# A hybrid decoder trunk on eight cores: places of three steps in a written order, the tiling of the input to the feed-forward, and window copies in 128-row pieces

## The chip, the cores and the metric

The kernel runs on one Trainium2 chip (trn2), on 8 cores at once, with no exchange between them. The metric is the device time in microseconds of the slowest core. Each core has TensorE (PE, matrix products), VectorE (DVE), ScalarE (ACT), GpSimd (POOL) and SyncE (SP, which here only issues transfers); each engine works through its own instructions in order, and semaphores tie the engines together.

## The reference

One inference step of one decoder layer, for 1024 prompt positions and 8 sequences of 8 new positions each with 4096 past ones. All data are fp32.

```python
h = rmsnorm(x, mix_pre_norm); qa, ka, va, qb, kb, vb, ga, gb = project(h, w_in, pos)  # rotary on a quarter
oa = diff_finish(diff_attn(qa, ka, va, lam), ...)   # softmax(q1 k1) - lam * softmax(q2 k2), 8 heads
ob = combine_groups(dilated attention of 3 groups, windows 128/512/2048, dilation 1/4/16, 4 heads)
m = sigmoid(ga) * oa + sigmoid(gb) * (ob @ w_b_up)
x = x + rmsnorm(m @ w_out, mix_post_norm)
u = rmsnorm(x, ffn_pre_norm) @ w_gu
x = x + rmsnorm((silu(u[:FFN]) * u[FFN:]) @ w_down, ffn_post_norm)
new_buf = jnp.stack([kc[:, t:], vc[:, t:]], axis=2)  # per window: old rows without the first 8, then 8 new ones
```

The sample's attention reads its past keys and values from a paged pool through a page table. The outputs are both x, all new keys and values, and the shifted window buffers.

## The kernel before

**Split.** Each core owns 128 prompt tokens and one sample sequence (8 tokens): OWN = 136 columns. Keys and values of all 1024 prompt tokens are computed on every core (KT = 8 tiles of the model dimension); queries, gates, merge and feed-forward only for the own 136.

**First stage, `prompt`.** Its work is a list of steps that `prompt_schedule` writes out. TensorE, ScalarE and VectorE each walk this one list and do their share of each step, so a step's place in the list sets its place on every engine. Steps are tuples (kind, n, i). ("k", s, i) and ("v", s, i) are key and value products of section s; their weights are split into a high and a low fp32r part, and each product is a sum of three, 24 matrix products in all (L1000, L1020). ScalarE copies their results out of PSUM (L1286 into p_kT, L1307 into p_val). Products alternate between two banks, so a product waits for the copy of the one before the last. ("pair", n, 0) scores two heads, n and n + 1, of the dilated groups; ("exp", n, 0) is ScalarE's exp of one (L1331, two operations), ("combine", n, 0) VectorE's denominator, ("turn_a", n, g) transposes up to four probability blocks on TensorE (L1073) with a copy by ScalarE into p_aT (L1322), and ("values", n, 0) multiplies them with the values (L1082); a unit below BH = 4 has nine blocks, so its third turning has one. Turnings and values share two banks in the same way. d_score, d_turn and d_values are the sample's attention over two pages each (L1099, L1105, L1118).

**The split of weights.** While the last product of a section's keys or values runs, ScalarE makes the high part of the next weights in four slices (L1223) and VectorE the low part (L1414); slice by slice they wait until TensorE is done with the old ones. On both engines this stands ahead of their other share of that step.

**Transfers.** SP issues the weight loads in a fixed order, each waiting until its home is free. POOL issues page loads (L902): 32 of them, each of two halves of 512 KB, into two buffers; load l waits until the product that used load l - 2 is done. Behind a load it issues one piece of the window copies (L909, `SHIFTS`, HBM to HBM), from load SHIFT_AFTER (counted from 0) on, until all pieces are issued.

**Second stage, `merge_and_ffn`.** Weights come in a ring of eight units of 512 KB. Products of 136 columns: eight groups up, eight out (L1907), then a mean of squares, IDLE idle products (L1912), and the feed-forward's groups. The first LEAD of those run tile by tile with h2 as VectorE makes it (L1921, over QUARTERS of two tiles; multiplication L2059, addition L2062), the others one after another (L1927); an fp32 product of 128 by 128 with 136 columns is two passes of TensorE, 0.23 us. Behind group 3 stands the mean of the new x (L1933). Its squares come from `add_normed` (L2031, L2034), ScalarE (L1977) and `add_squares` (L2005). After the down products (L1943) the last mean, root and reciprocal lead to `add_normed` by halves, and SP stores each half of y (L1869).

Of the kernel before, what the change touches and what calls it, by code (L numbers as in the profile page):

```python
# [14 lines left out]
ALU = mybir.AluOpType  # L15
# [8 lines left out]
P = 128  # L24
D = 1024
KT = D // P
# [3 lines left out]
OWN = P + DEC_T  # L30
# [4 lines left out]
AH, BH = 8, 4  # L35
BW = BH * E
WIN, DIL = (128, 512, 2048), (1, 4, 16)
NG = len(DIL)
# [171 lines left out]
def prompt_schedule():  # L210
# [148 lines left out]
    def second_units_later(steps):  # L359

        kinds = [step[0] if step[0] in ("q", "k", "v", "gate") else None for step in steps]
        out, held = [], []
# [14 lines left out]
        out.remove(first)  # L377
        out.insert(out.index(("k", NG, 2)) + 1, first)
        return out

# [39 lines left out]

SHIFT_ROWS = 256
SHIFTS = [(g, at, min(SHIFT_ROWS, w - DEC_T - at)) for g, w in enumerate(WIN) for at in range(0, w - DEC_T, SHIFT_ROWS)]
SHIFT_AFTER = 10
OPENING = 16
# [1361 lines left out]
def merge_and_ffn(nc, d, sb, ps, sem, keep, s_y_out, block):  # L1786
# [3 lines left out]
    with ctx:  # L1790
# [8 lines left out]
        rstd = [sb(ctx, f"m_rstd{i}", [P, OWN]) for i in range(3)]  # L1799
        h2 = sb(ctx, "m_h2", [P, KT, OWN])  # L1800
# [6 lines left out]
        y_gained = sb(ctx, "m_y_gained", [P, KT, OWN])  # L1807
# [33 lines left out]
        HALVES = (slice(0, KT // 2), slice(KT // 2, KT))  # L1841
        QUARTERS = [slice(k, k + 2) for k in range(0, KT, 2)]
        LEAD, IDLE = 2, 10

# [17 lines left out]
        @block.sync  # L1862
        def _(sp):
            for u in range(U_GATE + RING, N_UNITS):
                sp.wait_ge(s_y, used(u - RING))
                sp.dma_start(ring[slot_of(u)][:, :], d["w_own"][u, :, :]).then_inc(s_w[slot_of(u)], 16)
            for j, half in enumerate(HALVES):
                sp.wait_ge(s_x1, 2 + j + 1)
                sp.dma_start(d["y"][:, half, :], x[:, half, :]).then_inc(s_y_out, 16)  # L1869

        @block.tensor
        def _(pe):
# [41 lines left out]
            for g in range(LEAD):  # L1914
                lead.append((group(G_GU + g), weights()))
                unit += 1
            for q, pair in enumerate(QUARTERS):
                pe.wait_ge(s_h2, q + 1)
                for out, w in lead:
                    for k in range(pair.start, pair.stop):  # L1920
                        mm = nc.tensor.matmul(out, w[:, k * P:(k + 1) * P], h2[:, k, :], start=(k == 0), stop=(k == KT - 1))  # L1921
                    if q == len(QUARTERS) - 1:
                        mm.then_inc(s_y, 1)
# [69 lines left out]
        def _(dve):  # L1993
# [30 lines left out]

            def add_normed(i, outputs, then):

                nonlocal norms
                dve.wait_ge(s_ea, outputs)
                for j, half in enumerate(HALVES):
                    r = rstd[i][:, :].unsqueeze(1).broadcast_to([P, KT // 2, OWN])  # L2030
                    nc.vector.tensor_tensor(y[:, half, :], y[:, half, :], r, ALU.mult).then_inc(s_n, 1)  # L2031
                    norms += 1
                    dve.wait_ge(s_n, norms)
                    nc.vector.tensor_tensor(x[:, half, :], x[:, half, :], y[:, half, :], ALU.add).then_inc(s_x1, 1)  # L2034
                    then(j, half)

# [19 lines left out]
            dve.wait_ge(s_yg, OUTS)  # L2056
            for half in QUARTERS:
                r = rstd[0][:, :].unsqueeze(1).broadcast_to([P, 2, OWN])
                nc.vector.tensor_tensor(y_gained[:, half, :], y_gained[:, half, :], r, ALU.mult).then_inc(s_n, 1)  # L2059
                norms += 1  # L2060
                dve.wait_ge(s_n, norms)
                nc.vector.tensor_tensor(h2[:, half, :], y_gained[:, half, :], x_gained[:, half, :], ALU.add).then_inc(s_h2, 1)  # L2062
            add_normed(0, OUTS, lambda j, half: None)
            add_squares(1, OUTS + 2)
# [19 lines left out]
            invert(2)  # L2084
            add_normed(2, OUTS + DOWNS, lambda j, half: None)
            dve.wait_ge(s_x1, 4)
# [155 lines left out]
```

## Time and profile before

| | us |
|---|---|
| three runs: lowest, median, highest | 590.58, 591.1, 631.29 |
| the profiled execution | 590.98 |
| its slowest core, first to last instruction | 589.2 |
| the other cores | 585.3 to 587.1 |
| TensorE busy in the 589.2 | 570.3 (97%) |
| VectorE, ScalarE, GpSimd busy | 273.0, 198.2, 91.1 |
| moved from and to memory | 123.21 MB, mean 209 GB/s |

The highest run belongs to a disturbed execution. The profile is of the slowest core. In its groups, out<-in are the program's names, L is the line of the kernel before, and "idle before" is time in which that engine did nothing ahead of the instruction, with what ended it. PEld is TensorE's weight load, which overlaps its products. Products are pipelined, so one lasts longer than the distance between two.

### The profile page before, as it was taken

What the parts mean: (1) busy time and instruction counts of PE and PEld (TensorE: products, weight loads), DVE (VectorE), ACT (ScalarE), POOL (GpSimd) and SP (SyncE); (2) the same over time, 40 slices, a digit from 0 to 9 for tenths busy, and PEclk for the clock granted to TensorE, in tenths of its full rate; (3) what the DMA queues carried; (4) which work ended last, traced back from release to release, by engine and by line L of the source; (5) the groups of instructions that cost most, each with busy time, mean ns of one, the idle gap of its engine ahead of it and who ended that gap; (6) DMA issues with size and microseconds to landing.
All of it is one profiled execution on the core that took longest, in us unless ns stands there. A gap on an engine that the chain in (4) does not pass through costs nothing.

```text
span 589.2 us, 11717 instructions; the slowest of 8 cores (585.3 to 589.2 us)
## 1 busy us (share of the span) xinstructions
PE 570.3 (97%) x4761; PEld 520.7 (88%) x4761; DVE 273.0 (46%) x700; ACT 198.2 (34%) x454; POOL 91.1 (15%) x116
## 2 busy tenths in 40 slices
PE   7899999899999999999999999999999999999994
PEld 7899989798897978988898888988889999999994
DVE  2686996504552345642574344654561722221002
ACT  3885334423423333342244333334344200001111
POOL 3800220211221333232122221000000000000000
PEclk8999999989999999999999999999999999999999
DMA  8999526642637748685645534069977688888970
GB/s 221 296 321 296 139 72 189 219 144 72 226 95 254 228 127 252 226 254 163 204 154 194 184 132 145 30 207 332 303 215 258 202 277 283 292 276 280 313 253 38
DMA packets 35221, 123.21 MB, mean 209 GB/s; under 512 B 6000, under 2 KB 10000, under 8 KB 32176
## 3 DMA queue, kind: packets, MB, share of 16 engines
q1 hardware_dynamic: 25344, 83.30, 42.8%
q0 software_dynamic: 9824, 39.17, 21.3%
q8 instruction: 38, 0.62, 0.4%
q14 instruction: 15, 0.12, 0.1%
HBM read 119.94 MB, written 7.96 MB: 217 GB/s over the span
## 4 chain that ended last, share of the span: by engine, by line
PE 90%; DMA 2%; ACT 2%; DVE 2%; POOL 2%; issue 1%; SPq 1%; ACTq 0%; DVEq 0%
PE p_z L1020 21%; PE p_z L1000 17%; PE m_b L1927 13%; PE m_b L1943 7%; PE p_z L1131 5%; PE p_z L990 4%; PE p_t L1082 4%; PE p_z L1118 3%; PE p_scores L1045 3%; PE m_b L1907 2%; DMA p_prob<-xT 2%; PE p_z L1099 2%; PE p_t L1073 2%; PE p_z L1014 1%; POOL xg L871 1%
## 5 line engine op out<-in xcount | busy, mean ns | idle before, releaser
L1020 PE MATMUL p_z<-p_whi,h_hi 128*128 128x256 f32 x328 | 95.4, 291 | 0.6 <-ACT p_val L1307 0.5
L1020 PE MATMUL p_z<-p_wlo,h_hi 128*128 128x256 f32 x328 | 92.1, 281 | 0.0
L1020 PE MATMUL p_z<-p_whi,h_lo 128*128 128x256 f32 x328 | 91.9, 280 | 0.0
L1927 PE MATMUL m_b<-m_h,ring 128*128 128x136 f32 x672 | 78.2, 279 | 0.0
L1927 PEld LDWEIGHTS m_b<-m_h,ring 128*128 128x128 f32 x672 | 78.0, 190 | 0.0
L1000 PE MATMUL p_z<-h_hi,p_whi 128*128 128x344 f32 (+1 forms) x224 | 73.5, 328 | 2.0 <-ACT p_kT L1286 2.0
L1000 PE MATMUL p_z<-h_lo,p_whi 128*128 128x344 f32 (+1 forms) x224 | 71.1, 317 | 0.0
L1000 PE MATMUL p_z<-h_hi,p_wlo 128*128 128x344 f32 (+1 forms) x224 | 71.0, 317 | 0.0
L1020 PEld LDWEIGHTS p_z<-p_whi,h_hi 128*128 128x128 f32 x328 | 61.8, 188 | 10.0 <-issue 6.2
L1020 PEld LDWEIGHTS p_z<-p_wlo,h_hi 128*128 128x128 f32 x328 | 61.8, 188 | 0.0
L1020 PEld LDWEIGHTS p_z<-p_whi,h_lo 128*128 128x128 f32 x328 | 61.7, 188 | 0.0
L902 POOL DMA_INDIRECT p_pages<-cache_k,p_rows x32 | 31.4, 981 | 142.7 <-PE p_z L1099 125.4
L1000 PEld LDWEIGHTS p_z<-h_hi,p_whi 128*128 128x128 f32 x224 | 42.7, 191 | 7.1 <-ACT p_kT L1286 3.7
L902 POOL DMA_INDIRECT p_pages<-cache_v,p_rows x32 | 30.5, 952 | 84.2 <-PE p_z L1118 46.6
L1000 PEld LDWEIGHTS p_z<-h_hi,p_wlo 128*128 128x128 f32 x224 | 42.7, 191 | 0.0
L1000 PEld LDWEIGHTS p_z<-h_lo,p_whi 128*128 128x128 f32 x224 | 42.6, 190 | 0.0
L1943 PE MATMUL m_b<-m_hid,ring 128*128 128x136 f32 x352 | 40.9, 279 | 0.0
L1943 PEld LDWEIGHTS m_b<-m_hid,ring 128*128 128x128 f32 x352 | 40.8, 190 | 0.0
L1286 ACT ACTIVATE p_kT<-p_z 128x344 f32<-128x344 f32 (+1 forms) x28 | 12.4, 444 | 60.2 <-PE p_z L1000 60.2
L1307 ACT ACTIVATE p_val<-p_z,p_rstd 128x256 f32<-128x256 f32 x37 | 17.4, 472 | 43.4 <-PE p_z L1020 43.4
L1414 DVE TENSOR_TENSOR p_wlo<-p_raw,p_whi 128x512 fp32r<-128x512 f32 x36 | 24.5, 690 | 12.6 <-ACT p_whi L1223 11.6
L1983 ACT ACTIVATE m_silu<-m_gate 128x136 f32<-128x136 f32 x22 | 7.0, 317 | 64.3 <-DVE m_gate L2071 64.2
(313 smaller groups left out, 914.4 us busy)
## 6 DMA issues: line engine op xcount, KB each, us to landing
ring<-w_own SPq DMA_DIRECT2D x90, 512.0 KB, 4.9
p_raw<-w_sections SPq DMA_DIRECT2D x13, 1024.0 KB
old_win_sample<-state_win POOLq DMA_DIRECT2D x8, 512.0 KB
p_kT<-w_sections SPq DMA_DIRECT2D x3, 1024.0 KB, 11.8
p_pages<-xT SPq DMA_DIRECT2D x4, 516.0 KB, 14.1
p_prob<-w_sections SPq DMA_DIRECT2D x2, 1024.0 KB, 6.9
p_pages<-w_sections SPq DMA_DIRECT2D x2, 1024.0 KB, 8.3
p_raw<-w_own SPq DMA_DIRECT2D x4, 512.0 KB, 4.0
```

What stands on the lines that cost most here:

```text
L902: pool.indirect_dma_start(pages[l % RING_A][:, j, :], None, src[:, :], bass.IndirectOffsetOnAxis(rows[:, g:g + 1], 0)).then_inc(s_page[l % ...
L990: mm = nc.tensor.matmul(z[:, 0:OWN], raw(l)[:, k, i * P:(i + 1) * P], xg[:, k, 0:OWN], start=(k == 0), stop=(k == KT - 1))
L1000: mm = nc.tensor.matmul(z[:, 0:cols.stop - cols.start], a[:, k, half * P:(half + 1) * P], b[:, k, cols], start=(k == 0 and part_ == 0), st ...
L1020: mm = nc.tensor.matmul(z[:, 0:CW], a[:, k, tok], b[:, k, :], start=(k == 0 and part_ == 0), stop=(k == KT - 1 and part_ == 2))
L1045: mm = nc.tensor.matmul(scores[:, c, b * P:(b + 4) * P], qT[half, h, 0:P], key_tiles(NG + h // 2, h % 2, half, b, 4), start=True, stop=True)
L1082: mm = nc.tensor.matmul(t[:, 0, :], aT[:, b, :], val[buf][:, at, half * P:(half + 1) * P], start=(b == 0), stop=(b == blocks_of(n) - 1))
L1118: mm = nc.tensor.matmul(z[32 * q:32 * q + 32, 0:256], d_pT[:, b, 32 * q:32 * q + 32], v, start=(b == 0), stop=(b == blocks - 1))
L1131: mm = nc.tensor.matmul(z[:, 0:OWN], w[:, k * P:(k + 1) * P], h_own[:, k, 0:OWN], start=(k == 0), stop=(k == KT - 1))
L1307: nc.scalar.activation(val[buf][:, at, :], z[:, 0:CW], ACT.Copy, scale=rstd_of(tiles_of(n)[i])).then_inc(s_evac, 1)
L1414: nc.vector.tensor_tensor(w_lo[:, ks, :], raw(l)[:, ks, :], w_hi[:, ks, :].bitcast(F32), ALU.subtract).then_inc(s_wlo, 1)
L1927: mm = nc.tensor.matmul(out, w[:, k * P:(k + 1) * P], h2[:, k, :], start=(k == 0), stop=(k == KT - 1))
L1943: mm = nc.tensor.matmul(out, w[:, k * P:(k + 1) * P], hid[:, f, :], start=(f == 0), stop=(f == FB - 1))
```

## The change

Two steps move in the list: ("exp", 1, 0) from ahead of ("k", 3, 1) to right behind it, and ("turn_a", 3, 2) from behind ("v", 3, 7) to right behind ("d_values", 3, 0), which is ahead of it. The window copies go in 21 pieces of up to 128 rows (256 KB) in place of 11 of up to 256, and begin after page load 7 (l = 6) in place of 11. In the second stage h2 is made and used in steps of 1, 1, 2, 2 and 2 tiles in place of four of two; three groups lead in place of two; 9 idle products in place of 10; and the last `add_normed` and the stores of y go in three quarters and one quarter in place of halves. The first `add_normed` keeps its halves.

```diff
--- before.py
+++ after.py
@@ -376,6 +376,9 @@
         first = ("turn_a", 0, 0)
         out.remove(first)
         out.insert(out.index(("k", NG, 2)) + 1, first)
+        for step, ahead in ((("exp", 1, 0), ("k", NG, 1)), (("turn_a", BH - 1, 2), ("d_values", BH - 1, 0))):
+            out.remove(step)
+            out.insert(out.index(ahead) + 1, step)
         return out
 
     def squares(first, last):
@@ -418,9 +421,9 @@
     return 16 * ((unit - AHEAD) // RING + 1)
 
 
-SHIFT_ROWS = 256
+SHIFT_ROWS = 128
 SHIFTS = [(g, at, min(SHIFT_ROWS, w - DEC_T - at)) for g, w in enumerate(WIN) for at in range(0, w - DEC_T, SHIFT_ROWS)]
-SHIFT_AFTER = 10
+SHIFT_AFTER = 6
 OPENING = 16
 
 
@@ -1839,8 +1842,9 @@
         G_DOWN = G_GU + GUS
         N_UNITS = U_GATE + U_UP + U_OUT + U_GU + U_DOWN
         HALVES = (slice(0, KT // 2), slice(KT // 2, KT))
-        QUARTERS = [slice(k, k + 2) for k in range(0, KT, 2)]
-        LEAD, IDLE = 2, 10
+        STEPS = [slice(0, 1), slice(1, 2)] + [slice(k, k + 2) for k in range(2, KT, 2)]
+        PARTS_OUT = (slice(0, 3 * KT // 4), slice(3 * KT // 4, KT))
+        LEAD, IDLE = 3, 9
 
         def product(g):
 
@@ -1864,7 +1868,7 @@
             for u in range(U_GATE + RING, N_UNITS):
                 sp.wait_ge(s_y, used(u - RING))
                 sp.dma_start(ring[slot_of(u)][:, :], d["w_own"][u, :, :]).then_inc(s_w[slot_of(u)], 16)
-            for j, half in enumerate(HALVES):
+            for j, half in enumerate(PARTS_OUT):
                 sp.wait_ge(s_x1, 2 + j + 1)
                 sp.dma_start(d["y"][:, half, :], x[:, half, :]).then_inc(s_y_out, 16)
 
@@ -1914,12 +1918,12 @@
             for g in range(LEAD):
                 lead.append((group(G_GU + g), weights()))
                 unit += 1
-            for q, pair in enumerate(QUARTERS):
+            for q, pair in enumerate(STEPS):
                 pe.wait_ge(s_h2, q + 1)
                 for out, w in lead:
                     for k in range(pair.start, pair.stop):
                         mm = nc.tensor.matmul(out, w[:, k * P:(k + 1) * P], h2[:, k, :], start=(k == 0), stop=(k == KT - 1))
-                    if q == len(QUARTERS) - 1:
+                    if q == len(STEPS) - 1:
                         mm.then_inc(s_y, 1)
             for g in range(LEAD, GUS):
                 out, w = group(G_GU + g), weights()
@@ -2022,17 +2026,16 @@
                     else:
                         ins.then_inc(s_tot, 1)
 
-            def add_normed(i, outputs, then):
+            def add_normed(i, outputs, parts_of_sum):
 
                 nonlocal norms
                 dve.wait_ge(s_ea, outputs)
-                for j, half in enumerate(HALVES):
-                    r = rstd[i][:, :].unsqueeze(1).broadcast_to([P, KT // 2, OWN])
+                for half in parts_of_sum:
+                    r = rstd[i][:, :].unsqueeze(1).broadcast_to([P, half.stop - half.start, OWN])
                     nc.vector.tensor_tensor(y[:, half, :], y[:, half, :], r, ALU.mult).then_inc(s_n, 1)
                     norms += 1
                     dve.wait_ge(s_n, norms)
                     nc.vector.tensor_tensor(x[:, half, :], x[:, half, :], y[:, half, :], ALU.add).then_inc(s_x1, 1)
-                    then(j, half)
 
 
             nc.vector.tensor_tensor(gain_of_both[:, :], gains[:, POST_MIX, :], gains[:, PRE_FFN, :], ALU.mult).then_inc(s_both, 1)
@@ -2054,13 +2057,13 @@
             invert(0)
 
             dve.wait_ge(s_yg, OUTS)
-            for half in QUARTERS:
-                r = rstd[0][:, :].unsqueeze(1).broadcast_to([P, 2, OWN])
-                nc.vector.tensor_tensor(y_gained[:, half, :], y_gained[:, half, :], r, ALU.mult).then_inc(s_n, 1)
+            for step in STEPS:
+                r = rstd[0][:, :].unsqueeze(1).broadcast_to([P, step.stop - step.start, OWN])
+                nc.vector.tensor_tensor(y_gained[:, step, :], y_gained[:, step, :], r, ALU.mult).then_inc(s_n, 1)
                 norms += 1
                 dve.wait_ge(s_n, norms)
-                nc.vector.tensor_tensor(h2[:, half, :], y_gained[:, half, :], x_gained[:, half, :], ALU.add).then_inc(s_h2, 1)
-            add_normed(0, OUTS, lambda j, half: None)
+                nc.vector.tensor_tensor(h2[:, step, :], y_gained[:, step, :], x_gained[:, step, :], ALU.add).then_inc(s_h2, 1)
+            add_normed(0, OUTS, HALVES)
             add_squares(1, OUTS + 2)
             invert(1)
             for f in range(FB):
@@ -2082,7 +2085,7 @@
                 dve.sem_inc(s_hid, 1)
             add_as_they_come(2, OUTS + 2)
             invert(2)
-            add_normed(2, OUTS + DOWNS, lambda j, half: None)
+            add_normed(2, OUTS + DOWNS, PARTS_OUT)
             dve.wait_ge(s_x1, 4)
```

## Rows read from the trace of the kernel before

**Rows 1.** the page: GB/s of 40 slices, and shares of the chain that ended last

```profile
GB/s 221 296 321 296 139 72 189 219 144 72 226 95 254 228 127 252 226 254 163 204 154 194 184 132 145 30 207 332 303 215 258 202 277 283 292 276 280 313 253 38
...
PE 90%; DMA 2%; ACT 2%; DVE 2%; POOL 2%; issue 1%; SPq 1%; ACTq 0%; DVEq 0%
```

**Rows 2.** waits of TensorE: us in total, times, longest us

```profile
PE p_z L1000 <- ACT p_kT L1286: 2.0, 1, 2.0
PE p_t L1082 <- ACT p_aT L1322: 1.5, 1, 1.5
```

**Rows 3.** cores: span and mean granted clock of TensorE

```profile
core 3: 589.2 us, clock 0.992
...
core 6: 587.1 us, clock 0.994
```

**Rows 4.** timeline, core 3: start us, us, engine, line, operation, [idle before <-releaser]

```profile
115.91 1.13 ACT L1331 ACTIVATE p_prob<-p_prob,p_st 128x1024 f32<-128x1024 f32 x1
...
117.42 0.43 ACT L1286 ACTIVATE p_kT<-p_z 128x344 f32<-128x344 f32 x1
...
117.91 0.43 PE L1000 MATMUL p_z<-h_hi,p_whi 128*128 128x344 f32 x1 [1.96 <-ACT p_kT L1286]
```

**Rows 5.** windows, core 3: stretch, its us, TensorE busy (count), clock, DMA share, GB/s

```profile
120.00:124.00 4.00, 4.00 (x22) 0.68 0.30 112
...
180.00:184.00 4.00, 2.54 (x22) 1.00 0.57 158
```

**Rows 6.** timeline of TensorE: the third turning on core 3, then core 6

```profile
124.63 0.33 PE L1073 MATMUL p_t<-ident,p_oA 128*128 128x128 f32 x1 [0.25 <-ACT p_aT L1322]
...
117.54 0.43 PE L1000 MATMUL p_z<-h_hi,p_whi 128*128 128x344 f32 x1 [1.73 <-ACT p_kT L1286]
...
122.71 0.33 PE L1073 MATMUL p_t<-ident,p_oA 128*128 128x128 f32 x1 [0.25 <-ACT p_aT L1322]
```

**Rows 7.** timeline, core 3, around unit 3's last turning and values

```profile
178.79 0.38 ACT L1367 ACTIVATE p_dval<-p_z 128x256 f32<-128x256 f32 x1 [0.26 <-PE p_z L1118]
...
180.39 3.03 DVE L1414 TENSOR_TENSOR p_wlo<-p_raw,p_whi 128x512 fp32r<-128x512 f32 x4 [0.57 <-ACT p_whi L1223]
...
182.96 0.27 ACT L1322 ACTIVATE p_aT<-p_t 128x128 f32<-128x128 f32 x1
...
183.33 2.25 PE L1082 MATMUL p_t<-p_val,p_aT 128*128 128x128 f32 x18 [1.46 <-ACT p_aT L1322]
```

**Rows 8.** timeline, core 3, from the reciprocal to the mean of group 3

```profile
456.98 0.44 DVE L2059 TENSOR_TENSOR m_y_gained<-m_y_gained,m_rstd 128x272 f32<-128x272 f32 x1
...
458.04 3.94 PE L1921 MATMUL m_b<-m_h,ring 128*128 128x136 f32 x32 [0.32 <-DVE m_h L2062]
...
463.90 1.20 DVE L2005 TENSOR_TENSOR m_sq<-m_sq 128x544 f32<-128x544 f32 x2 [0.72 <-ACT m_sq L1977]
465.42 0.54 PEld L1933 LDWEIGHTS m_mean<-m_sq,ones 128*128 128x128 f32 x4
```

**Rows 9.** groups of instructions: count, busy us, mean ns, idle before

```profile
L2071 DVE TENSOR_TENSOR m_gate<-m_b,m_rstd 128x136 f32<-128x136 f32 x22 | 6.6, 300 | 27.3 <-PE m_b L1927 26.7 <-DVE m_hid L2079 0.4
```

**Rows 10.** timeline, core 3, an addition of the closing norm

```profile
584.18 0.73 DVE L2034 TENSOR_TENSOR x_own<-x_own,m_y 128x544 f32<-128x544 f32 x1
```

**Rows 11.** transfers: issuing engine, count, KB each, us to landing

```profile
p_kT<-w_sections SPq DMA_DIRECT2D x3, 1024.0 KB, 11.8
...
y<-x_own SPq DMA_DIRECT2D x2, 272.0 KB, 2.1
...
x_own<-xT SPq DMA_DIRECT2D x1, 512.0 KB, 16.5
```

**Rows 12.** timeline of core 3: a page load, its use, and a shift

```profile
164.52 0.94 POOL L902 DMA_INDIRECT p_pages<-cache_v,p_rows  x1 [5.72 <-PE p_z L1118]
...
177.65 1.07 PE L1118 MATMUL p_z<-p_pages,p_dkeep 128*32 128x256 f32 x16
...
181.17 0.56 POOL L909 DMA_DIRECT2D old_win_sample<-state_win  x1
```


## The prediction

> **What bounds the kernel.** I read the page first, then the waits of TensorE, then the stretches that the change touches in the timeline. TensorE is the bound: the chain of work that ended last is 90% TensorE [rows 1], so a microsecond counts only if it is taken from a gap or a slow stretch of TensorE, or from the tail behind its last product. The waits of TensorE are short and few. Two of the three longest lie at lines that the change touches: 2.0 us at a key product (L1000) behind ScalarE's copy into p_kT, and 1.5 us at the values of a unit (L1082) behind ScalarE's copy into p_aT [rows 2]. The page's time is that of the slowest core, core 3 with 589.2 us; core 6, the next, has 587.1 [rows 3]. The reader should ask why core 3 is 2.1 us behind, since the change may remove just that.
>
> **Second unit's exp behind a key copy.** ScalarE works in the order of the list. Today it does exp 0, exp 1, and only then copies ("k", 3, 1) out of PSUM. TensorE is done with d_score 1 at 115.95 (117.91 less the idle time) and needs that copy before ("k", 3, 2), as only two product banks exist. The second unit's exp starts at 115.91, the copy at 117.42, and TensorE resumes at 117.91: 0.49 us after the copy began, and 1.96 us idle [rows 4]. In the changed order the copy takes exp 1's place at 115.91, so TensorE resumes near 115.91 + 0.49 = 116.40. That is 1.51 us earlier; 0.45 us of the gap stays. Exp 1 then runs beside ("k", 3, 2) and ends about 0.43 us later than now, some 117.9. Behind it on ScalarE wait d_score 1's exp and the copy of ("k", 3, 2), which isn't produced before 120; on VectorE its next reader is combine 1, three key products away. So the delay is covered by about 2 us of a key product; without that cover it would cost 0.43 us.
>
> The gap has a second price on core 3. After it the granted clock falls: between 120 and 124 us the mean is 0.68, so most of that stretch was granted 1.2 GHz in place of 2.4 [rows 5]. From the end of the gap to the third turning of unit 0, core 3 takes 124.63 - 117.91 = 6.72 us, while core 6, which has the same gap (1.73 us) and keeps its clock, takes 122.71 - 117.54 = 5.17 us [rows 4, 6]. The slow clock costs core 3 1.55 us. No other core shows this fall. A remaining gap of 0.45 us is far below the 1.96 us ahead of the fall, core 6's gap of 1.73 us was followed by none, nor was core 3's own second one of 1.46 us, where the clock from 180 to 184 is 1.00 [rows 5]; so I take the fall as gone, with 0 as the other bound. The Trainium skill says the same from its side ("TensorE: Matmul & The Clock Gate", section "What's actually happening": the throttled state is the default and activity releases it); the trace agrees in direction only, since core 6 had nearly the same gap and no fall.
>
> **The last turning.** Unit 3's third turning has one block. Now it stands behind ("v", 3, 7); its two passes follow that product, and its copy waits on ScalarE behind four slices of the weight split and the copy of ("v", 3, 7), until 182.96. The unit's values start at 183.33 after 1.46 us idle [rows 7]. Moved ahead of ("v", 3, 7), the passes follow d_values 3 (about 178.65) and the copy (0.27 us) fits into ScalarE's free time between its copy of d_values, which ends at 179.17, and the first split slice at 179.73: the spare time, 179.73 - 179.17, is 0.56 us [rows 7]. If it weren't there, the split would slip by 0.27 us, with most of a value product as cover. The passes cost the same 0.2 us in the new place. The values then start as soon as ("v", 3, 7) is through, at 183.33 - 1.46 = 181.87: 1.46 us earlier. They take 2.25 us, so ("k", 4, 0) begins at about 184.1; the last slice of its low weights is made by 183.42 (180.39 + 3.03), so no new wait appears there. SP's loads stay in their order; they only follow TensorE.
>
> **Merge input (h2), LEAD and IDLE.** After the reciprocal VectorE now makes two tiles at once: 0.44 us for the multiplication from 456.98 and as much for the addition, and TensorE starts at 458.04 [rows 8]. Operations of one tile (136 columns) take 0.30 us [rows 9]. The first tile of h2 is ready 2 x 0.14 = 0.28 us earlier, TensorE starts at 457.76, and with IDLE 9 its filler ends one product (0.23 us) earlier, so that it isn't late. With three leading groups a one-tile step is 3 x 0.23 = 0.70 us of products, against about 0.55 us that VectorE needs for the next tile, so TensorE is not starved; the third group supplies this cover. But two more operations cost VectorE 2 x (2 x 0.30 - 0.44) = 0.32 us at most before add_normed, and from add_normed hangs the folded sum of squares, done at 465.10, which TensorE wants after group 3. TensorE gets there at 465.42 now [rows 8]. After the change it gets there at 465.14 and finds the sum at about 465.4. The 0.28 us won at the front is waited for again. I count 0; bounds 0.1 lost and 0.28 won.
>
> **The end.** add_normed in 3/4 and 1/4 makes four operations of the same total: by 0.44 us for 272 columns and 0.73 for 544 [rows 8, 10] an operation costs 0.16 us plus 1.03 ns a column, hence 1.00 + 1.00 + 0.44 + 0.44 against 4 x 0.73, no change. Only the last store shrinks, from 272 to 136 KB, which lands 2.1 us after issue now [rows 11]. At some 320 GB/s, as in this core's fullest slices [rows 1], 136 KB less are 0.4 us; the first store, now 408 KB and issued 0.5 us later, may still hold it up. I take 0.2, bounds 0 and 0.4.
>
> **The shifts.** The same bytes move, 21 times up to 256 KB instead of 11 times up to 512, after page loads 7 to 27 rather than 11 to 21. Each costs POOL 0.56 us of issuing [rows 12], so ten more are 5.6 us, always behind both halves of its own page load, on an engine that then waits for TensorE. What they could harm is the next page load. In the stretch with shifts the tightest one that I found has its halves issued from 164.52 and is used at 177.65, 13.1 us later [rows 12]. The slowest group of 1 MB weight loads, in the crowded opening, lands in 11.8 us in the median [rows 11]. That fits, so I take 0. The lower bound is 0 too: TensorE shows no wait on a transfer that finer pieces could shorten.
>
> The Trainium skill speaks against smaller transfers ("DMA: Bandwidth & Descriptors", section "Anatomy of one DMA — SWDGE (gpsimd) path": about 2.0 us fixed per transfer plus its bytes at 436 GB/s). By that rule ten more transfers are an estimated 20 us more of queue time, which leaves the sum alone unless a page load runs late. For the last store the rule gives an estimated 2.6 us for 272 KB where the trace has 2.1, and 2.3 us for half, a gain of 0.3 where I take 0.2.
>
> **The sum.** Gap 1.51 + clock 1.55 + turning 1.46 + front 0 + end 0.2 + shifts 0 = 4.72 us off core 3: 589.2 - 4.7 = 584.5. Core 6, without the fall of the clock, loses 3.2 and comes to 583.9, so core 3 or one like it still sets the time. The profiled execution took 590.98 us, 1.8 above its span; the median of the runs, 591.1, is the same within 0.1. So 584.5 + 1.8 = 586.3, and the prediction is 586.3 us, 0.8% less.
>
> **Rivals.**
> The clock falls anyway. One core in eight fell, so chance has a part in it; also the products just ahead (d_score, 32 columns wide) fill little of the array, whatever the gap. Against it: the gap shrinks to under a quarter. Time: 586.3 + 1.55 = 587.9. Chance 0.13.
> The values don't come forward. If ("k", 4, 0) or the values met a new release just where the old one was (the split's last slice, the bank of a turning), the 1.46 us would come back: 587.8. For it: the split's last slice ends at 183.42, within 0.7 us of where it is needed if the key product wanted it at once. Against it: that slice holds the last two of eight k, wanted 2.8 us into the product. With smaller losses of this kind, in the moves or in the opening's transfers: chance 0.10.
> Page loads come late behind the shifts (slower than before). A load of 512 KB amid full queues took 16.5 us [rows 11]. Were that so in the shifts' stretch, the second half of the tightest load, issued 1.2 us after the first, would land 16.5 + 1.2 - 13.1 = 4.6 us late; at two such loads TensorE would lose 9.2 us, net 586.3 + 9.2 = 595.5. It decides from 4.7 us of waiting in all. Against it: from 150 to 320 us (slices 11 to 22 of 40) the core moves 95 to 254 GB/s, where it has reached over 320 [rows 1], and the next load of a page waits for TensorE, not for room. Chance 0.05. The page's fixed share per transfer, if it held the queue, would work through this mechanism.
> That the shifts bring nothing is part of the forecast.
>
> **How the numbers follow.** Forecast 0.72, clock 0.13, values 0.10, late pages 0.05. The likeliest case alone spans 585.5 to 587.0 (unknown terms of the front and the end, and 0.5 us between undisturbed runs). Up to the two rivals at 587.9 and some spread, and down to the case in which the front's 0.28 and the end's 0.4 are won too on a quick run, the range is 584.9 to 588.6. A difference of 2% (12 us) is about what a measurement of this kernel can tell from no change; no sum of terms here reaches it on the fast side. Faster by over 2%: 0.01; within 2%: 0.97; slower by over 2%: 0.02, a part of the late pages.
>
> **What would show it.** Right: the idle time before ("k", 3, 2) is near 0.45 us, and the clock near 120 us is 1.00 on all cores; L1082 waits for no copy into p_aT, and unit 3's values follow their value product; h2's first product starts some 0.3 us earlier relative to the reciprocal, and a short wait for m_sq appears before the mean of group 3. Wrong: a clock under 1.00 after the shortened gap, TensorE idle ahead of L1099 or L1118 between 155 and 330 us, or a wait at ("k", 4, 0). The prediction fails by more than its range if the slowest core's opening, which is bound by transfers, shifts by more than 2 us.

## The result and the profile after

| | before | after |
|---|---|---|
| median of seven runs each, us | 591.51 | 587.38 |
| lowest and highest | 590.58, 631.29 | 586.88, 606.21 |
| the profiled execution | 590.98 | 586.88 |
| its slowest core | core 3, 589.2 | core 5, 585.1 |

The ratio is 0.9941, with a 95% interval of 0.9918 to 0.9963, so the changed kernel takes about 3.5 us less (2.2 to 4.9); the medians differ by 4.1. In some executions part of the cores run for long at a lowered clock (the highest run of each kernel here, and most runs of e1 to e8): the ratios leave these executions out, and of them only the other cores, called undisturbed below, are read for spans and stretches. Predicted were 4.7 us less and 586.3 us. A second comparison of the same kernel on another chip (e9 below) gave 0.9927 [0.9898, 0.9956].

The first view is the list of cores, as in [rows 3]. The slowest is another one now.

```profile
core 3: 584.2 us, clock 0.995
...
core 5: 585.1 us, clock 0.991
core 6: 582.2 us, clock 0.994
```

Core 3 lost 5.0 us, core 6 lost 4.9, and the total lost 4.1. Such differences mix the change with what else varies from one execution to the next. So I read every core by stretches between landmarks that both kernels have: the first product of a line, or the last reciprocal. Within a stretch all eight cores agree to 0.3 us, except where the table says so.

| stretch on TensorE, us | before | after | e3: without both moves |
|---|---|---|---|
| first d_score to first d_values | 15.5 (core 3: 17.3) | 14.0 | 15.5 (core 3: 17.3) |
| first d_values to first gate product | 263.5 to 263.7 | 262.0 | 263.6 (core 0: 266.1, core 1: 264.3) |
| first up product to first product of h2 | 24.0 | 23.7 | 23.7 |
| from there to the mean of group 3 | 7.5 | 7.7 | 7.7 |
| from there to the first down product | 74.6 | 74.7 | 74.7 |
| first down product to the last reciprocal | 42.3 | 42.2 | 42.2 |
| last reciprocal to the end | 6.8 | 6.7 | 6.7 |

The first two rows hold nearly all of it: 1.5 + 1.55 = 3.05 us on each core. They belong to the two steps that the diff moves in the list (two, not the three of the title). The next three give 0.3 and take back 0.3. The rows of the waits of TensorE say the same, after the change on core 5. The 2.0 us of [rows 2] are 0.2, and the wait at the values of a unit (now L1085) isn't in the list any more. (Columns: engine, line and what it waited for; us in total, times, longest.)

```profile
PE p_z L1023 <- ACT p_val L1310: 0.5, 3, 0.2
PE p_t L1076 <- ACT p_aT L1325: 0.5, 2, 0.3
PE m_b L1925 <- DVE m_h L2065: 0.3, 1, 0.3
PE p_z L1003 <- ACT p_kT L1289: 0.2, 1, 0.2
```

The timeline of core 5 around the key product answers to [rows 4]. The copy into p_kT runs first, TensorE resumes 0.49 us after it began, and the second unit's exp (117.11) lies beside the product.

```profile
116.38 0.39 ACT L1334 ACTIVATE p_oA<-p_oA,p_st 128x128 f32<-128x128 f32 x1
...
116.77 0.43 ACT L1289 ACTIVATE p_kT<-p_z 128x344 f32<-128x344 f32 x1
...
117.11 1.14 ACT L1334 ACTIVATE p_prob<-p_prob,p_st 128x1024 f32<-128x1024 f32 x1
...
117.26 0.42 PE L1003 MATMUL p_z<-h_hi,p_whi 128*128 128x344 f32 x1 [0.21 <-ACT p_kT L1289]
```

The idle time there is 0.21 or 0.22 us on six cores, 0.37 on core 2 and 0.42 on core 3. The clock that [rows 5] had at 0.68 is 1.00 in the same stretch (windows of core 5: stretch, its us, TensorE busy, clock, DMA share, GB/s):

```profile
116.00:120.00 4.00, 3.79 (x34) 1.00 0.23 47
120.00:124.00 4.00, 3.75 (x36) 1.00 0.60 221
180.00:184.00 4.00, 4.00 (x32) 1.00 1.02 293
```

For the last turning, the timeline of core 5 answers to [rows 7]:

```profile
176.45 0.33 PE L1076 MATMUL p_t<-ident,p_oA 128*128 128x128 f32 x1
...
176.86 0.27 ACT L1325 ACTIVATE p_aT<-p_t 128x128 f32<-128x128 f32 x1
...
177.57 2.78 ACT L1226 ACTIVATE p_whi<-p_raw 128x512 fp32r<-128x512 f32 x4 [0.43 <-PE p_z L1023]
```

The turning stands ahead of the value product, its copy is through 0.44 us before the split begins, and ScalarE then waits for TensorE (0.43 us), not the reverse. In the window from 180 to 184 us TensorE is busy for 4.00 of 4.00 us, where it was busy for 2.54.

In the second stage, the timeline of core 5 answers to [rows 8]. The filler now ends 0.26 us ahead of the first tile of h2, three groups lead, and the sum of squares is late by 0.21 us:

```profile
453.80 5.80 PE L1925 MATMUL m_b<-m_h,ring 128*128 128x136 f32 x48 [0.26 <-DVE m_h L2065]
...
460.20 1.21 DVE L2009 TENSOR_TENSOR m_sq<-m_sq 128x544 f32<-128x544 f32 x2 [0.72 <-ACT m_sq L1981]
461.46 0.53 PEld L1937 LDWEIGHTS m_mean<-m_sq,ones 128*128 128x128 f32 x4 [0.21 <-DVE m_sq L2009]
```

At the end, add_normed makes operations of 1.01, 1.01, 0.43 and 0.44 us (same timeline, beside [rows 10]); the sum had 1.00 + 1.00 + 0.44 + 0.44. The two stores land 2.4 and 2.0 us after issue, where the two of [rows 11] took 2.1.

```profile
579.45 1.01 DVE L2035 TENSOR_TENSOR m_y<-m_y,m_rstd 128x816 f32<-128x816 f32 x1
580.49 1.01 DVE L2038 TENSOR_TENSOR x_own<-x_own,m_y 128x816 f32<-128x816 f32 x1
581.42 0.43 DVE L2035 TENSOR_TENSOR m_y<-m_y,m_rstd 128x272 f32<-128x272 f32 x1
```

And the page's chain of work that ended last, beside [rows 1]: TensorE's share rose from 90% to 93%.

```profile
PE 93%; DMA 2%; DVE 2%; ACT 2%; issue 1%; SPq 0%; DVEq 0%; ACTq 0%
```

### The profile page after: what moved, and what is told of

It reads as the page before. It is cut to its first block, busy times and chain, and to the rows that moved or that the text cites. A ratio compares the mean times of both kernels' runs of the same rounds, so it can differ in the third digit from the quotient of the medians.

```text
span 585.1 us, 11725 instructions; the slowest of 8 cores (582.2 to 585.1 us)
## 1 busy us (share of the span) xinstructions
PE 569.4 (97%) x4759; PEld 519.6 (89%) x4759; DVE 273.7 (47%) x702; ACT 198.2 (34%) x454; POOL 96.3 (16%) x126
## 4 chain that ended last, share of the span: by engine, by line
PE 93%; DMA 2%; DVE 2%; ACT 2%; issue 1%; SPq 0%; DVEq 0%; ACTq 0%
PE p_z L1023 21%; PE p_z L1003 18%; PE m_b L1931 13%; PE m_b L1947 7%; PE p_z L1134 5%; PE p_z L993 4%; PE p_t L1085 4%; PE p_z L1121 3%; PE p_scores L1048 3%; PE m_b L1911 2%; PE p_scores L934 2%; DMA p_prob<-xT 2%; PE p_z L1102 2%; PE p_t L1076 2%; PE p_z L1017 1%; PE m_b L1925 1%
## 5 line engine op out<-in xcount | busy, mean ns | idle before, releaser
L1931 PE MATMUL m_b<-m_h,ring 128*128 128x136 f32 x656 | 76.3, 279 | 0.0
L1931 PEld LDWEIGHTS m_b<-m_h,ring 128*128 128x128 f32 x656 | 76.1, 190 | 0.0
```

## The experiments

Diffs are against the kernel before or the changed kernel, as said. Three kinds of reading are used: the time against the kernel before, the stretches of single cores, and the spans of all undisturbed cores over all runs of a kernel.

### e1 and e2: each move alone

```diff
+        for step, ahead in ((("exp", 1, 0), ("k", NG, 1)),):                                  # e1, in before
+        for step, ahead in ((("turn_a", BH - 1, 2), ("d_values", BH - 1, 0)),):               # e2, in before
+            out.remove(step)
+            out.insert(out.index(ahead) + 1, step)
```

> The kernel before with ('exp', 1, 0) alone moved behind the key copy. My theory (two prices of the gap): on every core the stretch from the first d_score (L1102) to the first d_values (L1121) goes from 15.5 to 14.0 us, and no core shows a fall of the granted clock near 120 us. Rest of each core unchanged. Time 1.5 us less by the gap alone; how much more depends on how often the slowest core had the fall: by my sum 3.0 us less. Rival A (the clock falls anyway): at least one core shows a clock under 1.00 near 120 us and a stretch of 15.5 or more. Rival B (the slowest core is set by the opening, so the fall of the clock was worth little): each core 1.5 us less and the time 1.5 us less.

> The kernel before with ('turn_a', 3, 2) alone moved ahead of ('v', 3, 7). Theory: the stretch from the first d_values to the first gate goes from 263.5 to 262.0 us on every core, TensorE has no wait for p_aT at L1082, the first stretch stays at 15.5 us; time 1.5 us less. Rival (values don't come forward): a new wait at ('k', 4, 0) and 263.5 us as before.

With the exp moved alone, the first stretch is 14.0 us and the second stays at 263.5 (cores 4 to 7). With the turning alone, the second is 262.0 on all eight cores and the first stays at 15.5 or 15.6 on six of them. Each wait goes with its own move: on core 4 of e1 the waits of TensorE are

```profile
PE p_t L1085 <- ACT p_aT L1325: 1.2, 1, 1.2
PE p_z L1003 <- ACT p_kT L1289: 0.2, 1, 0.2
```

The median span of undisturbed cores is 587.0 for the kernel before beside them, 585.6 in e1 and 585.7 in e2: 1.4 and 1.3 us less, each close to its stretch. The ratios of the totals, 0.9951 [0.9853, 1.0048] and 0.9941 [0.9725, 1.0157], say nothing of this size. In e2, where the long gap is kept, the clock falls on the other two, 1 and 5, whose first stretch is 17.25 and 17.05 us, and core 1 (587.3 us) is the slowest of that execution. Core 1's windows (columns as above):

```profile
116.00:120.00 4.00, 2.22 (x11) 0.85 0.48 135
120.00:124.00 4.00, 4.00 (x23) 0.72 0.33 128
```

So the fall isn't tied to core 3.

### e3: the changed kernel without both moves

```diff
-        for step, ahead in ((("exp", 1, 0), ("k", NG, 1)), (("turn_a", BH - 1, 2), ("d_values", BH - 1, 0))):
-            out.remove(step)
-            out.insert(out.index(ahead) + 1, step)
```

> The changed kernel with both moves of the list taken back; h2, LEAD, IDLE, last norm and the window copies stay changed. Theory: first two stretches at 15.5 and 263.5 us as in the kernel before; from the first leading product to the mean of group 3, 7.7 us against 7.5, started 0.3 us sooner; time 0.1 to 0.3 us less than the kernel before, not told apart from none. Rival (the front's 0.28 us is kept): 0.5 us less.

Its two undisturbed runs took 590.71 and 592.65 us, and the median span of undisturbed cores is 587.2, beside 587.0 for the kernel before. The stretches are in the table above: the first two as before, the others as changed. So without the moves nothing of the gain is left that the spans can show; shifts, steps of h2, leading groups and the cut of the last sum are worth 0.2 us at most, as the sum had it. Core 3 had both waits back, 2.0 and 1.5 us, and the fall of the clock:

```profile
120.00:124.00 4.00, 4.00 (x18) 0.60 0.64 248
```

Yet core 3 wasn't the slowest of that execution:

```profile
core 0: 590.8 us, clock 0.990
...
core 3: 590.5 us, clock 0.987
```

Core 0 had no fall at this place, so taking 1.8 us from core 3 alone would have taken nothing from the time of this run. But core 0 had one at the other wait that the change removes. Its gap at the values of unit 3 was 2.23 us, where seven of the eight cores of the kernel before had 1.25 to 1.42 and core 3 had 1.46, and behind it the clock fell. Its timeline and windows:

```profile
183.22 3.85 PE L1082 MATMUL p_t<-p_val,p_aT 128*128 128x128 f32 x18 [2.23 <-ACT p_aT L1322]
```

```profile
180.00:184.00 4.00, 1.77 (x13) 0.90 0.92 199
184.00:188.00 4.00, 4.00 (x23) 0.68 0.98 263
```

Its second stretch is 266.1 us against 263.5 on most cores: 1.0 us of that is the longer gap, and the other 1.6 are about what a fall costs at the first gap. So the slowest core of e3 too was one that had fallen behind a wait that the change takes away.

### e4: the window copies alone

```diff
-SHIFT_ROWS = 256
+SHIFT_ROWS = 128
-SHIFT_AFTER = 10
+SHIFT_AFTER = 6
```

> The kernel before with the window copies alone in 21 pieces from page load 7. Theory: no change, TensorE shows no wait on a page and all stretches stay within 0.1 us. Rival (page loads come late behind the copies, or the copies had cost something before): the stretch from the first d_values to the first gate, 263.5 us, changes by more than 0.3 us.

The second stretch, which holds all page loads with shifts behind them, is 263.5 to 263.7 us on all cores, as before, and TensorE waits for no page on the slowest core. The median span is 587.0, as before. The copies cost nothing and bring nothing. The profiled execution took 591.0 us, set by core 2:

```profile
core 2: 589.2 us, clock 0.994
...
core 6: 587.1 us, clock 0.995
```

Core 2 is the one that shows the fall here (clock 0.75 from 116 to 120 us and 0.82 from 120 to 124, first stretch 17.05). So another core fell, in the same place, and this time it set the time.

### e5 and e6: a longer gap, idle and filled

To learn whether the fall comes from the idle time, e5 makes the gap longer: ScalarE copies a part of the scores onto itself twice, ahead of exp 1. e6 is the same with 15 idle fp32 products of TensorE in the gap.

```diff
+                    if n == 1:                                     # e5 and e6, ScalarE, in before
+                        again = prob[:, SEQ:2 * SEQ]
+                        for pad in range(2):
+                            nc.scalar.activation(again, again, ACT.Copy).then_inc(s_pad, 1)
+                            act.wait_ge(s_pad, pad + 1)
...
+                if step == ("k", NG, 2):                           # e6 only, TensorE
+                    pe.wait_ge(s_masked, masked(1))
+                    for _ in range(15):
+                        nc.tensor.matmul(scores[:, 0, 0:P], keep["ones"][:, :], keep["ones"][:, :], start=True, stop=True)
```

> The kernel before, with ScalarE copying unit 1's 1024 masked scores onto themselves twice ahead of their exp (values unchanged), so the key copy comes about 2.3 us later and TensorE's gap before ('k', 3, 2) is about 4.2 us in place of 1.96. In 32 cores traced with the 1.7 to 2.0 us gap, 5 showed the fall of the clock. Theory (the idle time brings the fall about): with the longer gap most of the eight cores, at least 6, show a clock under 1.00 behind it; the stretch from the first d_score to the first d_values is 17.8 us without and some 19.4 with a fall. Rival (the fall comes from something else near 120 us, such as the narrow d_score products): no more cores than before fall, 0 to 2 of 8.

> As the kernel with the long gap, but TensorE runs 15 idle fp32 products of 128 columns (some 3.3 us) into a score bank that VectorE is done with, before it waits for the key copy. Theory (idle time of TensorE brings the fall): same stretch of 17.8 us on every core and no fall, or at most one. Rival (the late copy itself, or what runs around it): as many falls as with the unfilled gap.

In e5 the gap is 3.90 us on core 4, and the first stretch 19.0 to 20.8 us over the eight cores, where 15.5 and the 2.2 us more of gap would make 17.7. On every core the clock behind the gap is lower than ahead of it. Core 4, whose die kept its clock up to the gap, shows it in the timeline and in the windows:

```profile
121.39 0.65 PE L1001 MATMUL p_z<-h_hi,p_whi 128*128 128x344 f32 x1 [3.90 <-ACT p_kT L1287]
```

```profile
116.00:120.00 4.00, 1.49 (x20) 0.96 0.27 92
120.00:124.00 4.00, 2.61 (x9) 0.50 0.76 230
124.00:128.00 4.00, 4.00 (x21) 0.68 0.03 10
```

0.50 is the lower of the two levels, 1.2 GHz. In e6 ScalarE is as late, but TensorE is busy but for 0.37 us, and the same windows of core 4 read

```profile
116.00:120.00 4.00, 4.00 (x41) 1.00 0.19 75
120.00:124.00 4.00, 3.63 (x27) 1.00 0.75 224
124.00:128.00 4.00, 3.75 (x35) 1.00 0.09 38
```

The first stretch is 17.7 us on cores 4 to 7, as without a fall. Cores 0 to 3 had 0.81 ahead of the gap and took 18.8 or 18.9 us; behind it their clock rose to 1.00. So idle time of TensorE makes the fall at this place. The narrow d_score products stand ahead of the gap in e6 and in the changed kernel too, so they alone don't. At 1.7 to 2.0 us it came on 5 of 32 cores (1 of 8 before, 2 in e2, 1 each in e3 and e4), at the 3.2 to 4.1 us of e5 on 8 of 8 (cores 0 and 1 had 0.81 ahead of it), at 0.2 to 0.5 us on none of the 40 cores of the five profiles of the changed kernel and its variants (after, e9 to e12). The Trainium skill has it so too ("TensorE: Matmul & The Clock Gate", section "What's actually happening": throttled is the default state, and activity releases it), and here the trace agrees: 0.50 behind an idle gap, 1.00 behind a filled one.

### e7 and e10: the mean one group later

If the wait for the squares is the price of the finer steps, a later mean should win it. e10 is the same kernel once more.

```diff
-                if g == 3:
+                if g == 4:
```

> The changed kernel with the mean of the new x after group 4 in place of 3, one group (1.86 us) later. Theory (the 0.3 us won at the front is waited for again at this mean): no wait for m_sq before the mean; from the last product up to the first down product 0.15 to 0.3 us less than in the changed kernel (there 23.7 + 7.7 + 74.7 = 106.1 us), time 0.2 us less, below what timing can tell; nothing else waits, as six banks leave room. Rival (the mean is then too late for the gates): a new wait of TensorE for a bank at L1931, no gain or a loss.

> The changed kernel with the mean of the new x after group 4 in place of 3, on cores whose clock is not lowered late in the run. Theory (0.2 us is waited for at that mean): first up product to last reciprocal 148.35 us in the kernel before and in the one with both moves taken back; here 148.1 to 148.2; fastest cores 0.2 us below the changed kernel's. Rival (later stages take it back): 148.35 as before.

In e7 (612.1 us beside 613.79 for the kernel before) the mean waits for nothing; its total says nothing of 0.2 us. In e10 the ratio is 0.9926 [0.9897, 0.9955]. The wait at the mean is gone and another has come two groups on, where TensorE needs the bank that VectorE's gate multiplication (L2074) reads, and that hangs from the later mean. The timeline of core 3:

```profile
460.37 0.54 PEld L1937 LDWEIGHTS m_mean<-m_sq,ones 128*128 128x128 f32 x4
...
462.59 0.30 DVE L2074 TENSOR_TENSOR m_gate<-m_b,m_rstd 128x136 f32<-128x136 f32 x1
462.94 15.24 PEld L1931 LDWEIGHTS m_b<-m_h,ring 128*128 128x128 f32 x131 [0.18 <-DVE m_gate L2074]
```

From the first up product to the last reciprocal it takes 148.30 us, where the expectation had 148.1 to 148.2 and the changed kernel takes 148.33. The wait moved and cost nearly as much.

### e8: the window copy ahead of its page load

The loop that issues the two halves of a page load moves from ahead of the piece of SHIFTS to behind it.

```diff
-                for j in range(DUO):
-                    g = step[1] * DUO + j
-                    pool.indirect_dma_start(pages[l % RING_A][:, j, :], None, src[:, :],
...
+                for j in range(DUO):
+                    g = step[1] * DUO + j
+                    pool.indirect_dma_start(pages[l % RING_A][:, j, :], None, src[:, :],
```

> The changed kernel with each window copy issued ahead of the two halves of its page load in place of behind them, so that the load queues behind 256 KB in each direction and 0.6 us of issuing. Theory (page loads have room): TensorE waits for no page, stretches 14.0 and 262.0 us as in the changed kernel. Rival (loads are near their limit, so that the copies' place matters): idle time before L1102 or L1121, and the second stretch over 262.3 us.

Every page load with a shift is now issued behind 256 KB of copying, a harder order for the page loads than the changed kernel's. The timeline of POOL on core 6:

```profile
164.16 0.55 POOL L907 DMA_DIRECT2D old_win_sample<-state_win  x1 [4.65 <-PE p_z L1121]
165.02 0.97 POOL L912 DMA_INDIRECT p_pages<-cache_v,p_rows  x1 [0.31 <-issue]
166.30 1.19 POOL L912 DMA_INDIRECT p_pages<-cache_v,p_rows  x1 [0.30 <-issue]
```

On cores 6 and 7, whose clock was 1.00 throughout both, the stretches are 14.0 and 262.0 us, the same as changed, and TensorE waits for no page. The slack of the page loads is larger than a copy in front of them.

### e9: the changed kernel again

> The changed kernel once more, beside the kernel before on one chip and beside the version with the later mean. Theory: stretches 14.0 and 262.0 us, no fall of the clock near 120 us on any core; undisturbed cores 3.1 to 3.3 us below those of the kernel before (fastest 582.2 against 585.3), the slowest core of a run by that or, where the kernel before had the fall on its slowest core, by up to 4.8 us. Rival (the forecast's full 4.7 us holds for every run): the difference of the medians is 4.7.

587.36 us beside 590.75, ratio 0.9927 [0.9898, 0.9956]; 14.0 and 262.0 us on all eight cores and no fall of the clock behind the gap (the first stretch is 14.1 on core 0 and 14.3 on core 3). The median span of undisturbed cores is 583.3, before 586.7. The medians of the times differ by 3.4 us, so the rival, 4.7 in every run, isn't what this comparison shows.

### e11 and e12: fewer operations at the front

If the wait for the squares comes from VectorE's two operations more, making fewer should win it back. e11 has steps of 1, 3, 2 and 2 tiles and four leading groups, with the mean right behind them. e12 keeps three leading groups and the mean behind group 3, with steps of 1, 2, 2 and 3.

```diff
-        STEPS = [slice(0, 1), slice(1, 2)] + [slice(k, k + 2) for k in range(2, KT, 2)]
+        STEPS = [slice(0, 1), slice(1, 4), slice(4, 6), slice(6, 8)]      # e11, with LEAD 4
+        STEPS = [slice(0, 1), slice(1, 3), slice(3, 5), slice(5, 8)]      # e12
```

> The changed kernel with h2 in steps of 1, 3, 2 and 2 tiles (four steps, so VectorE makes no more operations than in the kernel before), four leading groups, and the mean of the new x right behind them, which is its old place behind group 3. Theory (the front's gain was lost because VectorE's two more operations delay the sum of squares, and a later mean moves the wait to a bank): the first product still starts 0.3 us sooner, the sum is as early as before relative to the reciprocal, TensorE waits for neither, from the first up product to the last reciprocal 148.1 to 148.15 us against 148.3 to 148.4 in both kernels. Rival (with four leads the first step of one tile is not enough cover for three tiles, and the wait lies inside the lead): 148.3 as before.

> The changed kernel with h2 in steps of 1, 2, 2 and 3 tiles and all else as changed (three leads, mean behind group 3). Theory: first product 0.3 us sooner, about 0.13 us waited for the second step inside the lead, no wait at the mean; from the first up product to the last reciprocal 148.2 us against 148.3 to 148.4. Rival (some other step takes it): 148.35.

From the first up product to the last reciprocal e11 takes 148.17 us and e12 148.12, against 148.33 changed and 148.34 before: 0.17 and 0.22 us less than the changed kernel. In e12 TensorE arrives at the mean and waits for nothing (the row has no idle time), 7.56 us behind the first product of h2, where the changed kernel took 7.66 (by the products; the last row is the weight load, 0.11 us ahead of the mean's first product):

```profile
460.37 1.21 DVE L2009 TENSOR_TENSOR m_sq<-m_sq 128x544 f32<-128x544 f32 x2 [0.72 <-ACT m_sq L1981]
461.67 0.54 PEld L1937 LDWEIGHTS m_mean<-m_sq,ones 128*128 128x128 f32 x4
```

As times, 587.57 us (ratio 0.9929 [0.9905, 0.9954]) and 587.19 (0.9923 [0.9900, 0.9947]) can't be told from the changed kernel. By the stretches e12 is the best of the versions, by 0.2 us.

## Why the prediction was right, and which term was mis-sized

The time, 587.38 us, lies in the range (584.9 to 588.6) and in the forecast's own mechanism, 1.1 us above the predicted value. Of the large terms only the clock's came out smaller in the time, by every reading, than the sum had it. By the steps:

- **The exp behind the key copy: right.** 1.5 us on every core (1.51 summed), by the stretch and by e1. The gap left is 0.21 us on most cores where 0.45 was expected: that was worked out from core 3's 1.96, and core 6 had 1.73. On core 3 it is 0.42.
- **The last turning: right, and a little small.** By the stretch and by e2 it is 1.55 us on most cores, where the idle time was 1.25, and 1.7 on core 3, where it was 1.46. The step "the passes cost the same 0.2 us in the new place" missed by that difference: on core 6 the values started 1.64 us behind the last product of ("v", 3, 7) and now start 0.12 behind it, while from the first d_values product to that last one it takes 3.89 us instead of 3.82, so the turning costs 0.07 us there. No new wait at ("k", 4, 0), so the rival "values don't come forward" is refuted.
- **The front of h2: right, at nothing.** 0.3 us won ahead of the first product, lost again up to the down products; 148.34 and 148.33 us in all. The short wait for m_sq that was forecast is there with 0.21 us. e10 shows that it isn't the place of the mean that costs it, and e11 and e12 that it is the number of VectorE's operations.
- **The end: right in size.** 0.13 us against 0.2. The last store of 136 KB lands 2.0 us after issue, hardly quicker than 272 KB did with 2.1. The prediction's second estimate for these stores, 2.3 and 2.6 us, came from a rule for transfers that GpSimd issues, while SP issues them; the measured 2.0 and 2.1 decide.
- **The shifts: right, at nothing.** e4 alone, and e8 in the harder order. The rival "late pages" is refuted. The 21 copies landed in 4.3 to 7.1 us each (median 5.9), so the queue was never quick; the page loads had room.
- **The clock: mis-sized.** "The slow clock costs core 3 1.55 us" and "I take the fall as gone" hold: no changed core shows it, and the rival "the clock falls anyway" is refuted. What failed is the step from there to the sum, "core 3 or one like it still sets the time": once core 3's loss is gone, the core that comes last is one with a late opening, and the sum had no term for that.

On the last point the runs show this. From its first d_score to its end core 6 takes 476.5 us where it took 479.65, so it gains 3.2 us for certain, as the sum had it, and the other cores without a fall gain 3.1 to 3.5. The measured gain is 3.5 us by the ratio and 4.1 by the medians here, 4.3 and 3.4 in e9: 0.2 to 1.1 us more, where the sum had 1.55 for the clock. With intervals of 1.3 and 1.7 us either way, neither comparison excludes the 4.7 of the forecast, so how much of the clock's term reaches the time stays open.

It isn't that fallen cores seldom set the time. In all four profiles that keep the long first gap the slowest core was a fallen one: core 3 before, core 1 in e2, core 2 in e4 (by 2.1 us), and in e3 core 0, behind the second gap. In the profiled pair core 3 lost 4.96 us from its first d_score to its end (481.61 to 476.65), even more than the 4.72 of the sum. But the slowest span fell by 4.1 alone, as core 5 came last, and its first d_score starts at 108.69 us, 1.1 us later than core 3's before (107.59).

Behind the first d_score all eight cores of the changed kernel take 476.4 to 476.7 us. Who is last is thus decided in the opening, which the change doesn't touch: core 6 starts its first d_score at 105.66. The windows of core 5 there, and then that of core 6:

```profile
44.00:48.00 4.00, 4.00 (x43) 1.00 0.70 274
48.00:52.00 4.00, 4.00 (x24) 0.60 1.01 336
```

```profile
48.00:52.00 4.00, 4.00 (x35) 1.00 0.97 308
```

From 48 to 52 us core 5 had 0.60 of the clock and made 24 products where core 6 made 35. A fall to the lower level thus remains elsewhere, and this one has no idle time of TensorE ahead of it: the engine was busy for 4.00 of 4.00 us from 44 to 48. What it did there, ahead of the key products, were 24 products of two columns each (timeline of core 5):

```profile
45.57 1.84 PE L968 MATMUL p_t<-ones,p_val 128*128 128x2 f32 x16
47.34 0.24 PE L972 MATMUL p_t<-ones,p_val 128*32 128x2 f32 x8
```

All cores run these. In the five profiles of the changed kernel and its variants six of 40 cores had a fall that began between 47 and 50 us, and in four of the five (all but e9) the slowest core was one of them. The cause was not tried; it is where a next change would start. The prediction had the opening as what could spoil it, but only if it shifted by more than 2 us, and no number for what it does to the slowest core of an ordinary run.

## What to carry to other kernels

On an engine that works in order, look at what stands ahead of a short copy that TensorE waits for: moving one step past it won 1.5 us twice, at no cost, because the moved work had a product as cover. Where the metric is the slowest of many cores, sum the certain gain from stretches that every core shows; for a gain that only the last core can have, ask which core comes last once it is gone, and what makes that one late. Here a wait removed upstream by making more, smaller operations came back at the next reader of the same engine (0.3 us won, 0.3 lost), and postponing that reader moved it once more; only fewer operations reduced it, by 0.2 us.

## What the runs showed of the hardware

- The same idle time doesn't always bring the clock down. With 1.7 to 2.0 us at the first gap it came on 5 of 32 cores, with 3.2 to 4.1 us on all eight of e5. At the values of unit 3, 1.25 to 1.46 us was followed by no fall on any core before, 2.23 us on core 0 of e3 was.
- Once down, it cost 1.5 or 1.6 us at the short gap; the stretches of the fallen cores are 1.5 to 1.8 us longer, as on three of the five the gap was up to 0.25 us longer too.
- The clock also fell where TensorE had not been idle, in the opening, behind products of two columns, on 6 of 40 cores.
- Halving a transfer at the tail hardly shortens it: 272 KB landed in 2.1 us, 136 KB in 2.0, 408 KB in 2.4.
- Copies from memory to memory of 256 KB took 4.3 to 7.1 us each beside weight and page loads, in the changed kernel (one line's instructions: count, duration in ns, first and last start):

```profile
L912 POOL DMA_DIRECT2D old_win_sample<-state_win x21: 550/552/563, 152.0 to 315.1; - x21
...
DMA to landing us min/median/max: 4.3/5.9/7.1
```

By the Trainium skill ("DMA: Bandwidth & Descriptors", section "Anatomy of one DMA — SWDGE (gpsimd) path") such a copy is an estimated 2.6 us (2.0 us and 256 KB at 436 GB/s). The measurement decides, and its median is more than twice that.
